# One inference step of a hybrid decoder: query banks and own scores in sampled attention, and when expert rows are fetched

## The diff under test

In sampled attention the query of a token is spread into one of two PSUM banks, two tokens ahead, and VectorE reads it there; nothing spreads the own keys and ScalarE copies neither query nor value. The scores of the 8 tokens with their own keys are computed for all at once, on 8 partitions, ahead of the loop, and a matmul with a column of ones puts them beside the others. The ring of pages has 7 buffers instead of 6. In the side job, the stages projection and merge fetch no slots beyond those that they use, and routing fetches its 6 slots once all queries are projected.

```diff
@@ -954,20 +954,21 @@
     with ExitStack() as st:
         m, banks = Region(c["arena"], c["free"]), Banks(nc, st)
         low = Region(c["arena"])
-        NRING = 6
+        NRING = 7
         o_all = m.sb("o_all", [P, len(g.tiles), H, DV])
         ring = [(low if r < 4 else m).sb(f"cached{r}", [P, PAGES, 512]) for r in range(NRING)]
         s0 = low.sb("s0", [P, NS, H, DV])
         assert low.at <= 2 * H * T + NP * H * DV
         kv = m.sb("kv", [P, H, DV])
-        v_sb = m.sb("v_sb", [P, H, DV])
         i_s = m.sb("i_s", [NS, H * DV])
         k_s = m.sb("k_s", [P, H, NS])
         q_z = m.sb("q_z", [P, H, NS, NS])
         oat = m.sb("oat_s", [P, H, NS])
-        q_b = m.sb("q_b", [P, 512])
-        own = m.sb("own", [P, 512])
-        sco = m.sb("sco", [P, G, 2, NS, H])
+        own = m.sb("own", [NS, 512])
+        own_sum = m.sb("own_sum", [NS, H, 2])
+        own_sco = m.sb("own_sco", [NS, 2, NS, H])
+        ones = m.sb("as_ones", [NS, 1])
+        sco = m.sb("sco", [P, PAGES, 2, NS, H])
         pr = m.sb("pr", [NR, G * PAGE])
         mx = m.sb("as_mx", [NR, 4])
         pown = m.sb("pown", [NR, NS])
...
         o_sb = m.sb("as_o", [NS, H, DV])
         o_sq = m.sb("as_sq", [NS, H, DV])
         o_ss = m.sb("as_ss", [NS, H])
-        qb_ps = banks.ps("qb_ps", [P, 512])
-        kb_ps = banks.ps("kb_ps", [P, 512])
+        qb_ps = [banks.ps(f"qb_ps{u}", [P, 512]) for u in range(2)]
         s_ps = banks.ps("s_ps", [NR, 2, 512])
         w_all = banks.ps("w_ps", [P, PAGES + 1, NS * H])
         w_ps, ow_ps = w_all[:, 0:PAGES], w_all[0:NS, PAGES]
         o_ps = banks.ps("as_o_ps", [NS * H, H, DV])
-        f_ps = kb_ps
+        f_ps, ot_ps = qb_ps[1], qb_ps[0]
         v_ps = banks.ps("hs_v_ps", [P, H, DV])
         so_ps = banks.ps("hs_o_ps", [NS, H, DV])
...
         decayed = top.sem("hs_decayed")
         new_ready = top.sem("hs_new_ready")
@@ -1068,21 +1067,28 @@
                                                 start=(b == 0), stop=(b == NS - 1))
                 last.then_inc(so_done, 1)
 
+            def spread_q(b):
+                if b >= 2:
+                    pe.wait_ge(q_used, b - 1)
+                nc.tensor.matmul(qb_ps[b % 2][:], c["pick"][:, b, :], c["q_new"][:], start=True, stop=True
+                                 ).then_inc(q_spread, 1)
+
+            spread_q(0)
+            spread_q(1)
             for b in range(NS):
-                if b >= 1:
-
-                    pe.wait_ge(q_used, b)
-                nc.tensor.matmul(qb_ps[:], c["pick"][:, b, :], c["q_new"][:], start=True, stop=True)
-                nc.tensor.matmul(kb_ps[:], c["pick"][:, b, :], c["k_new"][:], start=True, stop=True
-                                 ).then_inc(q_spread, 1)
                 if b == 0:
                     pe.wait_ge(s_landed, 32)
                 else:
-                    pe.wait_ge(v_copied, b)
+                    pe.wait_ge(kv_ready, b)
                 nc.tensor.matmul(v_ps[:].rearrange("p h d -> p (h d)"), c["pick"][:, b, :], i_s,
                                  start=True, stop=True).then_inc(v_spread, 1)
+                if b + 2 < NS:
+                    spread_q(b + 2)
+            pe.wait_ge(own_ready, 1)
+            nc.tensor.matmul(pr_scores[:, PAGES * P:PAGES * P + 1], own_sco.rearrange("p c b h -> p (c b h)"),
+                             ones, start=True, stop=True)
             pe.wait_ge(s_ready, 1)
-            for g in range(G):
+            for g in range(PAGES):
                 last = nc.tensor.transpose(pr_scores[:, g * P:(g + 1) * P],
                                            sco[:, g].rearrange("p c b h -> p (c b h)"), ident[:])
             last.then_inc(s_turned, 1)
@@ -1101,29 +1107,19 @@
                                             ring[b_ring(b)][:, g, :], start=False,
                                             stop=(b == NS - 1 and g == PAGES - 1))
                 last.then_inc(v_used, 1)
-                if b == NRING - 1:
+                if b == NRING - 2:
                     states()
             pe.wait_ge(osel_ready, 1)
             nc.tensor.matmul(f_ps[0:NS, :], c["own_token"][0:NS * H, :],
                              osel[:].rearrange("p h d -> p (h d)"), start=True, stop=True).then_inc(o_done, 1)
             pe.wait_ge(on_ready, 1)
             for h in range(H):
-                last = nc.tensor.transpose(qb_ps[:, h * NS:(h + 1) * NS], o_sb[:, h, :], ident[0:NS, 0:NS])
+                last = nc.tensor.transpose(ot_ps[:, h * NS:(h + 1) * NS], o_sb[:, h, :], ident[0:NS, 0:NS])
             last.then_inc(on_turned, 1)
 
         @block.scalar
         def _(act):
-            for b in range(NS):
-                act.wait_ge(q_spread, b + 1)
-                if b >= 1:
-                    act.wait_ge(q_used, b)
-                nc.scalar.copy(q_b[:], qb_ps[:]).then_inc(q_copied, 1)
-                act.wait_ge(v_spread, b + 1)
-                if b >= 1:
-                    act.wait_ge(kv_ready, b)
-                nc.scalar.copy(v_sb[:], v_ps[:]).then_inc(v_copied, 1)
-                if b == 0:
-                    side.act(*HEAD)
+            side.act(*HEAD)
             act.wait_ge(neg_ready, 1)
             nc.scalar.activation(pr[:, 0:PAGES * PAGE + 1], pr_scores[:, 0:PAGES * PAGE + 1], ACT.Exp,
                                  scale=QK_SCALE, bias=mx[:, 1:2], accum_out=mx[:, 2:3]).then_inc(exp_done, 1)
@@ -1131,7 +1127,7 @@
             act.wait_ge(ms_ready, 1)
             nc.scalar.activation(o_ss[:], o_ss[:], ACT.Sqrt).then_inc(rms_ready, 1)
             act.wait_ge(on_turned, 1)
-            nc.scalar.activation(oat, qb_ps[:, 0:H * NS].rearrange("p (h b) -> p h b", h=H),
+            nc.scalar.activation(oat, ot_ps[:, 0:H * NS].rearrange("p (h b) -> p h b", h=H),
                                  ACT.Copy, scale=c["subln"][:, 0:1]).then_inc(oat_stored, 1)
             side.act(*TAIL)
 
@@ -1146,31 +1142,35 @@
             link(v.memset(q_z[:], 0.0))
             for b in range(NS):
                 v.tensor_scalar(q_z[:, :, b, b], q_s[:, :, b], HG_SCALE, None, ALU.mult).then_inc(qz_ready, 1)
+            link.mark(v.memset(ones, 1.0))
+            link(v.tensor_tensor(own, c["k_new"], c["q_new"], ALU.mult))
+            link(v.tensor_reduce(own_sum, own.rearrange("p (h c d) -> p h c d", h=H, c=2), AX_X, ALU.add))
+            for k in range(2):
+                last = v.tensor_tensor(own_sco[:, k], bcast(own_sum[:, :, k], [NS, NS, H], 1),
+                                       c["pick"][:, :, 0:H], ALU.mult)
+                last.then_inc(own_ready, 1) if k else link(last)
             side.dve(*HEAD)
             for b in range(NS):
                 r = b % NRING
                 k_rows = ring[r]
-                dve.wait_ge(q_copied, b + 1)
+                dve.wait_ge(q_spread, b + 1)
                 dve.wait_ge(row_landed[r], 16 * PAGES * (b // NRING + 1))
-                link(v.tensor_tensor(k_rows, k_rows, bcast(q_b[:], [P, PAGES, 512], 1), ALU.mult))
+                v.tensor_tensor(k_rows, k_rows, bcast(qb_ps[b % 2][:], [P, PAGES, 512], 1), ALU.mult
+                                ).then_inc(q_used, 1)
+                dve.wait_ge(q_used, b + 1)
                 for k in range(2):
 
                     last = v.tensor_reduce(
                         sco[:, 0:PAGES, k, b, :],
                         k_rows.rearrange("p g (h c d) -> p g h c d", h=H, c=2)[:, :, :, k, :], AX_X, ALU.add)
                     last.then_inc(ring_free, 1) if k else link(last)
-                link(v.tensor_tensor(own[:], kb_ps[:], q_b[:], ALU.mult))
-                last = v.tensor_reduce(sco[:, PAGES, :, b, :].rearrange("p c h -> p h c"),
-                                       own[:].rearrange("p (h c d) -> p h c d", h=H, c=2), AX_X, ALU.add)
-                last.then_inc(q_used, 1)
-                dve.wait_ge(q_used, b + 1)
                 if b == 0:
                     dve.wait_ge(s_landed, 32)
                 v.tensor_tensor(s0[:, b], s0[:, b], bcast(f_s[:, :, b], [P, H, DV], 2), ALU.mult).then_inc(decayed, 1)
-                dve.wait_ge(v_copied, b + 1)
+                dve.wait_ge(v_spread, b + 1)
                 if b:
                     dve.wait_ge(new_ready, b)
-                v.tensor_tensor(kv[:], v_sb[:], bcast(k_s[:, :, b], [P, H, DV], 2), ALU.mult).then_inc(kv_ready, 1)
+                v.tensor_tensor(kv[:], v_ps[:], bcast(k_s[:, :, b], [P, H, DV], 2), ALU.mult).then_inc(kv_ready, 1)
                 dve.wait_ge(decayed, b + 1)
                 dve.wait_ge(kv_ready, b + 1)
                 v.tensor_tensor(s0[:, b], s0[:, b], kv[:], ALU.add).then_inc(new_ready, 1)
...
+        self.ahead = 0 if build in (project, merge) else RING - self.LAG
...
@@ -1573,7 +1574,7 @@
         pool, c = self.nc.gpsimd, self.c
         while self.asked < min(ENTRIES, self.open):
             self.record()
-        to = min(self.open * SLOTS, self.due(done, total) + RING - self.LAG)
```

(7 more changed lines are left out.)

## What the kernel has to compute

```python
# sampled attention: each of 8 tokens attends to 512 cached positions (4 pages of 128) and to itself
k_past = cache_k[l, page_table].reshape(n_dec, past, H_A, 2, DH_QK)
v_past = cache_v[l, page_table].reshape(n_dec, past, H_A, DV_A)
k_all = jnp.concatenate([k_past, ka_s], axis=1)
v_all = jnp.concatenate([v_past, va_s], axis=1)
s = jnp.einsum('bqhcd,bkhcd->bhcqk', q, k).astype(jnp.float32) * (DH_QK ** -0.5)
p = jax.nn.softmax(s, axis=-1)
a = p[:, :, 0] - lam * p[:, :, 1]
o = jnp.einsum('bhqk,bkhd->bqhd', a, v)
# HGRN2 of a sampled token
S = jnp.exp(lt)[..., None] * S + kt[..., None] * vt[..., None, :]
o = jnp.einsum('bhk,bhkv->bhv', qt, S)
# experts: 8 heads x 16 of 16,384 experts for every token
u = expert_u[idx]
a = jax.nn.gelu(jnp.einsum('td,thkd->thk', xb, u), approximate=False)
out = jnp.einsum('thk,thkd->td', w * a, expert_v[idx])
```

## The kernel as it stood

| | before |
|---|---|
| median of 3 runs | 3791.6 us (3787.95 to 3791.97) |
| profiled execution, its own time | 3794.72 us |
| span of that execution | 3792.9 us |
| TensorE matmul busy | 2866.7 us (76%) |
| VectorE busy | 2472.7 us (65%) |
| ScalarE busy | 927.4 us (24%) |
| GpSimd busy | 1008.3 us (27%) |
| mean DMA rate | 284 GB/s |

### Profiler output for the unedited kernel

How to read it: one execution, slowest core, us unless ns; L and a number is a source line. 1 busy time by engine, 2 the same in 40 slices (tenths; PEclk the granted TensorE clock), 3 DMA queues, 4 the chain that set the end, 5 groups by cost and what they waited for, 6 DMA issues and landing times. The chain is left out here.

```text
span 3792.9 us, 30326 instructions
## 1 busy us (share of the span) xinstructions
PE 2866.7 (76%) x9486; PEld 1610.6 (42%) x9486; DVE 2472.7 (65%) x5235; ACT 927.4 (24%) x2188; POOL 1008.3 (27%) x746
## 2 busy tenths in 40 slices
PE   6749469535972795446398518699999999999998
PEld 5437334333531442322153316445555555555554
DVE  2231746784869667876477689666666666666666
ACT  1220111642311114611133025411112111121111
POOL 0000024222420343154143000033333333333332
PEclk9769689667986897766699758899999999999999
DMA  6233289557970896565698315599999999999996
GB/s 218 75 111 139 81 347 390 205 203 256 403 312 17 341 376 257 203 218 175 237 384 354 111 48 212 216 413 397 396 394 401 409 409 398 394 396 399 397 405 250
DMA packets 249838, 1075.90 MB, mean 284 GB/s; under 512 B 25336, under 2 KB 87800, under 8 KB 162240
## 3 DMA queue, kind: packets, MB, share of 16 engines
q0 software_dynamic: 99872, 704.82, 47.4%
q1 hardware_dynamic: 149808, 369.17, 25.8%
HBM read 1008.35 MB, written 65.55 MB: 283 GB/s over the span
## 5 line engine op out<-in xcount | busy, mean ns | idle before, releaser
L1588 POOL DMA_INDIRECT arena<-in_experts,arena x640 | 913.3, 1427 | 1951.6 <-DVE arena L1631 1929.6
L1631 DVE SCALAR_TENSOR_TENSOR arena<-arena 128x1024 f32<-128x1024 f32 x640 | 821.0, 1283 | 105.0 <-ACT arena L1609 104.8
L1667 DVE CUSTOM_DVE_ANT_0 arena<-arena 128x1024 f32<-128x1024 f32 x640 | 782.0, 1222 | 81.8 <-DMA arena<-in_experts,arena 76.3
L2238 PE MATMUL d_s_ps<-arena 128*128 128x384 f32 x2048 | 687.6, 487 | 21.0 <-DMA arena<-in_ut 20.9
L2247 PE MATMUL d_acc<-arena 128*128 128x512 f32 x1536 | 679.4, 592 | 0.0
L2238 PEld LDWEIGHTS d_s_ps<-arena 128*128 128x128 f32 x2048 | 386.9, 189 | 327.4 <-issue 80.2
L2247 PEld LDWEIGHTS d_acc<-arena 128*128 128x128 f32 x1536 | 290.9, 189 | 341.6 <-issue 307.4
L1607 ACT ACTIVATE arena<-arena 128x1 f32<-128x1 f32 x640 | 129.2, 202 | 952.6 <-DVE arena L1667 951.9
L2293 DVE TENSOR_TENSOR arena<-arena 128x384 f32<-128x384 f32 x128 | 71.7, 560 | 442.6 <-ACT arena L2270 431.5
L1609 ACT ACTIVATE arena<-arena 128x1 f32<-128x1 f32 x640 | 188.4, 294 | 20.8
L2270 ACT ACTIVATE arena<-d_s_ps 128x384 f32<-128x384 f32 x128 | 63.0, 492 | 440.9 <-PE d_s_ps L2238 440.9
(11 more groups left out here) (446 smaller groups left out, 3308.4 us busy)
## 6 DMA issues: line engine op xcount, KB each, us to landing
arena<-in_ut SPq DMA_DIRECT2D x128, 512.0 KB, 12.7
arena<-in_vd SPq DMA_DIRECT2D x128, 512.0 KB, 9.5
arena<-in_w_t SPq DMA_DIRECT2D x96, 512.0 KB, 8.3
wd_scratch<-arena SPq DMA_DIRECT2D x12, 2048.0 KB, 6.5
arena<-wd_scratch SPq DMA_DIRECT2D x16, 1536.0 KB, 25.7
arena<-in_w_n SPq DMA_DIRECT2D x9, 2048.0 KB, 7.6
arena<-in_w_out SPq DMA_DIRECT2D x24, 512.0 KB, 8.3
arena<-in_w_query SPq DMA_DIRECT2D x24, 512.0 KB, 3.5
```

What stands on the lines that cost most here:

```text
L1588: pool.indirect_dma_start(out=c["ring"][:, s0 % RING, :], out_offset=None, in_=self.io["experts"], in_offset=bass.IndirectOffsetOnAxis(ap= ...
L1631: dve.scalar_tensor_tensor(out=h, in0=c["ring"][:, r, D:2 * D], scalar=c["coef"][:, r:r + 1], in1=h, op0=ALU.mult, op1=ALU.add).then_inc(s ...
L1667: dve.tensor_tensor_reduce(out=u, in0=u, in1=self.entry(i)["n2"], scale=1.0, scalar=0.0, op0=ALU.mult, op1=ALU.add, accum_out=c["dots"][:, ...
L2238: last = nc.tensor.matmul(s_ps[j % 2][:, 0:DN], us[j % NU][:, k, :], n2t[:, :, k, :], start=(k == 0), stop=(k == KD - 1))
```

## Timing with the edit

New time over old: 0.9868, so faster.

The changed kernel takes 3740.12 us (median of 4 runs, 3737.44 to 3744.69), against 3791.51 us for the kernel before (4 runs, 3787.95 to 3791.97). The ratio is 0.9868, 95% interval 0.9851 to 0.9885: 50 us faster, 44 to 56. The profiled executions differ by 56.9 us in span, 3792.9 to 3736.0.

A forecast was written before the change was run, and what follows sets the result against it. Stages end at barriers, so shorter stages shorten the whole; VectorE paces the sampled loop. Term one, 26 us (sampled attention), and term two, 15 us (merge, routing, projections), make 41 us: 3750 us, range 3737 to 3767 us.

The forecast's parts named there:

- Sampled attention: Term one, loop over 8 tokens paced by VectorE: 28 us saved, less 2 us given back, 26 us.
- 3.8 us a token: Sampled loop: removing 2.36 us idle for the query copy and 1.44 us of own-key product and reduce saves 3.8 us.
- The 2 us given back for late V pages: Behind the sampled loop: GpSimd fetches V pages one after the other, perhaps slightly late; 2 us taken off the gain.
- The own scores did fit into the wait for the first pages: Sampled attention, before the loop: operations on all own scores fit into the first wait, for the first token's pages.
- the multiply took 2.28 us with the query in PSUM: Sampled loop: VectorE's multiply was expected to cost the same with the query in PSUM.
- the idle 2.36 us of a token: Sampled loop: VectorE stands idle 2.36 us per token for the copy of the query; the change takes it away.
- End of merge and start of routing: Without early slots, group c's routing starts 5.5 us earlier and waits 4.5 us less: 10 us; group b 4.5 us.
- the fetches moved behind the queries cost nothing: Routing: the fetches moved there run under VectorE's sorting and cost nothing.
- half a microsecond for each projection: Projections: each gives half a microsecond, counted in term two of 15 us.
- The way to the other side: Busy VectorE holds up GpSimd's page and expert fetches; V late, routing ends late: 3830 us; chance of slower 0.03.

## Afterwards

### Why the prediction was right, and where it was not

The forecast was 3750 us, 41 faster, in a range of 3737 to 3767; measured are 3740, 50 to 51 faster: inside the range, near its fast end, as most terms were a little too small and one far too small. The main cause is the loop over the sampled tokens: VectorE's period per token fell from 10.61 to 6.70 us, and that stage from 156.6 to 127.7 us. With this part alone the kernel took 3764.1 us. The order of the fetches of expert rows gave the rest: alone, 3766.7 us. The kernel before took 3788.6 us when timed beside these two; by the ratios they are worth 28 and 25 us. Of the 3.91 us per token, 3.03 came from taking the work on the own key out of the loop, and 0.88 from reading the query in PSUM and releasing it early: with the own scores ahead of the loop but the query copied by ScalarE again, the period was 7.58 us.

- Sampled attention, forecast 26 us, measured 28.9 (and 2 more in the stage behind it). 3.8 us a token was right (3.91). The 2 us given back for late V pages were not needed: TensorE never waited for one, before or after. The own scores did fit into the wait for the first pages, with 8.85 us to spare, and the multiply took 2.28 us with the query in PSUM, as forecast.
- The forecast put the idle 2.36 us of a token down to the copy of the query by ScalarE. The sum was not hurt, but that was luck: the change removes the wait whatever its cause. The reading was wrong. With the query copied again and released late, and only the own scores taken out of the loop, VectorE waited 0.78 us. The signal that the copy waits for stood behind a second matmul, which spread the own key and took 1.7 us: that was most of the wait. And with one PSUM bank for the query instead of two the period was 6.71 us: the second bank adds nothing.
- End of merge and start of routing, forecast 10 us in group c and 4.5 in group b. Routing c started 6.1 us earlier (0.9 instead of 7.0 us behind VectorE's last sum) and the first matmul waited 3.5 instead of 8.3 us; the first matmul of routing b waited 3.6 instead of 7.8 us. Routing b and c became shorter by 4.3 and 4.8 us, in the mean over the profiled executions with and without early fetches in merge (the one that fetches at once in routing left out). That is the whole of the shorter waits, so the fetches moved behind the queries cost nothing, as forecast. Merge b and c, over all eight profiled executions, became shorter by 2.9 and 7.6 us; of that 0.9 and 6.1 are read at their ends, the rest is no more than their spread of 4 us.
- The step that was mis-sized: half a microsecond for each projection, for which the forecast gave no row. Projection b became 6.7 us shorter (196.9 to 197.7 us in the three executions with early fetches, 190.5 to 190.7 in the five without). Half a microsecond is about what GpSimd's own issuing would give, as its last fetch ended 1.2 us behind VectorE. What counted was the early slots in the DMA queues: the wait for the landing of the last store of k was 9.8 us, against 1.7 us without them, and the stage ends on that landing. With the early fetches put back in projection alone the wait was 9.6 us again. Projection c gained nothing: its last stores land before VectorE is done.
- The sum: 28.9 + 2 in the sampled part, and 6.7 + 2.9 + 4.3 + 7.6 + 4.8 = 26.3 for the fetches, make 57, and the two profiled executions differ by 56.9; the timed runs say 50, 44 to 56. Of the 6 to 7 us between, 5.6 are that the profiled execution of before was 3.2 us slower than its kernel's median and that of after 2.4 us faster. Single profiled executions of one kernel differ by some us in their stages, and projection c (213.6 us in the one of before, 208.7 to 210.9 in all others, with early fetches or not) is such a case, not an effect.
- The way to the other side, fetches held up by a VectorE that never rests, did not come. GpSimd's fetch of a page takes at most 1.32 us in the loop now; before, one in seven took 2.6 to 2.7 us.

### What to carry to other kernels

When an engine waits for a copy, look at which instruction carries the signal, and at what runs before it; taking an unneeded matmul off that path gave more here (about 1.6 us a token) than the direct read with the early release (0.9) or the second buffer (nothing). What is the same small work for every item of a loop belongs ahead of the loop, on as few partitions as it has rows, in a wait that is there anyway. A prefetch for the next stage was not free where this stage ended on the landing of a store, or where the next one began with a load: count the bytes that stand in the DMA queues at the barrier, not only the time to issue them.

### What the runs showed of the hardware

GpSimd's indirect fetch took 2.65 us beside a VectorE multiply of two operands from SBUF, and about 1 us when one of them was in PSUM. The timeline of the kernel before, first the multiply, then the fetch beside it:

```profile
1715.85 2.29 DVE L1155 TENSOR_TENSOR arena<-arena 128x2048 f32<-128x2048 f32 x1 [2.36 <-ACT arena L1120]
1716.32 2.65 POOL L1052 DMA_INDIRECT arena<-in_cache_v,cache_rows  x1 [0.30 <-issue]
```

With the query read from PSUM the fetches beside the multiply took 0.95 to 1.10 us, and with the query copied to SBUF again 2.27 to 2.73 us. The loop lost nothing by it: VectorE waited for no page after the first. The Trainium skill, page "SBUF — State Buffer", section "Who interferes with whom", says that a VectorE instruction with two SBUF inputs contends with a GpSimd instruction that reads SBUF, and one with at most one SBUF input does not; the three traces agree, as the fetch reads its row numbers from SBUF. A longer hold-up stands at the end of merge c in the kernel before. VectorE worked there without a pause on operands in SBUF, and one fetch took 9.91 us:

```profile
2078.39 9.91 POOL L1588 DMA_INDIRECT arena<-in_experts,arena  x1 [26.04 <-DVE arena L1631]
```

It ended 0.8 us behind VectorE's last sum. The four early fetches came after it, until 2093.9, and routing began at 2094.5. That their lateness has the same cause is likely, but no run tests it.

The first 512 KB of query weights in routing c, and the matmul on them, were delayed with slots issued ahead of them, and hardly with slots issued beside them. From the load to the matmul it took 8.3 us with five 1 MB slots issued ahead, four of them within the last 5.9 us; 3.8 us with three slots issued from 0.7 us behind the load; and 3.5 us with none. The Trainium skill, page "DMA: Bandwidth & Descriptors", section "Queues, rings and completion order", says that each DMA engine takes turns between the queues that have work for it, a packet at a time. The second of these times agrees with that; as the number of slots under way differed too, no run here shows whether the first does.
